# Cached attention: key blocks and score rows turned by products with the identity, not in transpose mode

**Profiler page.** How to read it: one execution, slowest core, us unless ns; L and a number is a source line. 1 busy time by engine, 2 the same in 40 slices (tenths; PEclk the granted TensorE clock), 3 DMA queues, 4 the chain that set the end, 5 groups by cost and what they waited for, 6 DMA issues and landing times.

```text
span 1775.4 us, 18999 instructions
## 1 busy us (share of the span) xinstructions
PE 1523.5 (86%) x7304; PEld 860.4 (48%) x7304; DVE 625.4 (35%) x1352; ACT 317.3 (18%) x663; POOL 129.5 (7%) x118
## 2 busy tenths in 40 slices
PE   4999998878969849999599999888897993999990
PEld 2455556545544524444244655655655451544440
DVE  1142133764663311111332404456466442111116
ACT  1001012332310101111111000333232010111112
POOL 0000100010000050000200010010000005000002
PEclk9999997787979869999799999877797995999995
DMA  8038443455542459998802302453562324999974
GB/s 290 0 120 240 126 138 114 143 145 128 110 153 72 143 200 343 370 372 324 289 18 72 124 6 83 109 181 120 129 143 76 117 101 183 333 364 367 369 268 172
DMA packets 135949, 317.58 MB, mean 179 GB/s; under 512 B 51396, under 2 KB 81604, under 8 KB 114756
## 3 DMA queue, kind: packets, MB, share of 16 engines
q1 hardware_dynamic: 106688, 187.44, 31.5%
q0 software_dynamic: 12672, 86.51, 15.7%
q10 hardware_dynamic: 16516, 42.63, 6.2%
HBM read 267.35 MB, written 49.19 MB: 178 GB/s over the span
## 4 chain that ended last, share of the span: by engine, by line
PE 62%; issue 16%; DVE 12%; DMA 5%; POOL 2%; ACT 2%; POOLq 0%; SPq 0%; DVEq 0%; ACTq 0%
PE ps L1712 20%; PE ps L2042 7%; PE ps L1998 6%; PE ps L2059 3%; PE ps L1816 3%; DVE ring L1073 3%; PE ps L1715 2%; PE ps L1779 2%; DVE z L1073 2%; DMA kbuf<-in_cache_k,idx_k 2%; PE ps L1761 1%; PE ps L1798 1%; PE ps L1745 1%; DMA ring<-in_w_in 1%; PE ps L1939 1%
## 5 line engine op out<-in xcount | busy, mean ns | idle before, releaser
L1712 PE MATMUL ps<-ring,xT 128*128 128x512 f32 (+1 forms) x896 | 370.9, 574 | 7.5 <-DMA ring<-in_w_in 6.8
L2042 PE MATMUL ps<-ring,z 128*128 128x512 f32 x608 | 272.2, 601 | 1.9 <-ACT z L814 1.9
L1712 PEld LDWEIGHTS ps<-ring,xT 128*128 128x128 f32 x896 | 171.3, 193 | 194.8 <-issue 182.0
L2042 PEld LDWEIGHTS ps<-ring,z 128*128 128x128 f32 x608 | 114.6, 194 | 133.2 <-issue 132.4
L814 ACT ACTIVATE ring<-ps 128x512 f32<-128x512 f32 (+2 forms) x186 | 96.1, 539 | 391.7 <-PE ps L1816 202.3
L814 ACT ACTIVATE z<-ps 128x512 f32<-128x512 f32 (+2 forms) x154 | 79.9, 543 | 454.0 <-PE ps L2042 250.6
L1073 DVE TENSOR_TENSOR z<-ps,vbuf 128x512 f32<-128x512 f32 (+3 forms) x84 | 47.6, 570 | 311.9 <-PE ps L1712 265.9
L2059 PE MATMUL ps<-ring,z 128*128 128x512 f32 x304 | 136.9, 593 | 2.3 <-DVE z L1569 2.3
L1073 DVE TENSOR_TENSOR z<-z,ps 128x256 f32<-128x256 f32 (+1 forms) x40 | 16.5, 412 | 294.7 <-ACT z L814 294.6
L1998 PE MATMUL ps<-ring,xT 128*128 128x512 f32 x256 | 112.0, 595 | 0.0
L1816 PE MATMUL ps<-tab,kbuf 128*128 128x128 f32 x512 | 98.4, 325 | 9.6 <-DMA kbuf<-in_cache_k,idx_k 4.5
(11 more groups left out here) (243 smaller groups left out, 1596.6 us busy)
## 6 DMA issues: line engine op xcount, KB each, us to landing
ring<-in_w SPq DMA_DIRECT2D x114, 1024.0 KB, 8.6
ring<-in_w_in SPq DMA_DIRECT2D x12, 2048.0 KB, 8.7
z<-expert_rows ACTq DMA_DIRECT2D x38, 512.0 KB, 9.0
expert_rows<-z ACTq DMA_DIRECT2D x38, 512.0 KB, 8.5
expert_rows<-zero SPq DMA_DIRECT2D x1, 12288.0 KB, 53.7
ring<-in_w_out SPq DMA_DIRECT2D x4, 2048.0 KB, 11.0
vbuf<-in_b_in SPq DMA_DIRECT2D x2, 1670.0 KB, 15.2
ring<-in_w_in SPq DMA_DIRECT2D x2, 1072.0 KB, 6.0
```

The lines of the kernel that those rows point to most:

```text
L1712: m = mm(ps[0:n, i % 4, 0:w], xTv[:, k, t * P:t * P + n], slab[at % 3][:, k, 0:w], start=(k == 0), stop=(k == KD - 1))
L2042: m = mm(ps[:, 2 + s, :].rearrange("p (w f) -> p w f", w=2), xgT[s][:, q, :], w13[s][:, :, q, :], start=(q == 0), stop=(q == KD - 1))
```

**Timings so far.**

| what | value |
|---|---|
| time, median of 3 runs | 1773.46 us (1771.76 to 1773.74) |
| the profiled execution's own time | 1777.24 us |
| span of the profile | 1775.4 us |
| TensorE products and turns, busy | 1523.5 us, 86% of the span |
| VectorE busy | 625.4 us, 35% |
| ScalarE busy | 317.3 us, 18% |
| granted TensorE clock over the span | 0.886 |
| granted clock, 240 to 480 us, mean of twelve 20 us stretches | 0.815 |
| granted clock, 1100 to 1340 us, the same | 0.815 |
| share of the chain that ended last: TensorE, VectorE | 62%, 12% |
| share of that chain in the key turns (L1816) | 3% |

**Reference program.**

```python
def fox_sample(q, k, v, logf, k_past, v_past, lf_past):
    ...
    suffix = (lax.cumsum(lf_past, axis=1, reverse=True) - lf_past).transpose(0, 2, 1)
    cn = jnp.cumsum(logf, axis=1).transpose(0, 2, 1)
    lp = jnp.einsum('bqhd,bkhd->bhqk', q, k_past) * scale + cn[..., :, None] + suffix[..., None, :]
    ln = jnp.einsum('bqhd,bkhd->bhqk', q, k) * scale + cn[..., :, None] - cn[..., None, :]
    ...
    p = jax.nn.softmax(jnp.concatenate([lp, ln], -1), -1)
    n_past = k_past.shape[1]
    return (jnp.einsum('bhqk,bkhd->bqhd', p[..., :n_past], v_past)
            + jnp.einsum('bhqk,bkhd->bqhd', p[..., n_past:], v))
```

**Patch.** Both places in the cached attention that call TensorE's transpose (`tr`) call an ordinary product (`mm`) instead, with the same stationary operand, the same identity as the moving operand and the same place in PSUM. No wait, no order and no other turn of the kernel changes (`turn_x`, `turn_qk`, the turns of the prompt's attention and of the experts stay as they are).

```diff
@@ turn_scores
                 for r in range(4):
-                    m = tr(ps[:, 2, r * P:(r + 1) * P], srow[j % 2][:, r * P:(r + 1) * P], idn)
+                    m = mm(ps[:, 2, r * P:(r + 1) * P], srow[j % 2][:, r * P:(r + 1) * P], idn, start=True, stop=True)
                 m.then_inc(e_s, 1)
@@ cache_step
                     for a in range(4):
-                        m = tr(ps[:, 0, a * P:(a + 1) * P], kv[:, g // 2 * 4 + a, g % 2 * P:(g % 2 + 1) * P], idn)
+                        m = mm(ps[:, 0, a * P:(a + 1) * P], kv[:, g // 2 * 4 + a, g % 2 * P:(g % 2 + 1) * P], idn, start=True, stop=True)
                     m.then_inc(e_kps, 1)
```

**After the run.** The edit cost 1.7% of the run time.

The changed kernel takes 1800.46 us (median of 4 runs, 1794.70 to 1803.93) against 1772.61 us before: ratio 1.0168, 95% interval 1.0118 to 1.0219. It is slower, by 1.2 to 2.2%.

A forecast was written before the change was run, and what follows sets the result against it. No single engine was taken as the bound of the stage, with TensorE busy 205.67 of 240 us in the second layer. Of 91 us added work some 50 would land, less some 25 regained: net plus 24, 1797 us, range 1758 to 1832.

The forecast's parts named there:

- the direction: Sign of the whole change: slower, at a chance of 0.64; faster by over 0.2% had 0.29, within 0.2% 0.07.
- Growth of a group: Cached attention: four turns made products grow by about four more instruction spacings, 0.52 us at full clock, 0.96 at half.
- The work of all groups: 128 key and 16 score groups, 144 x about 0.63 us, add 91 us of TensorE work.
- seven groups in ten at full clock: Key groups at 0.77 us each, between 0.66 and 1.04 us, so about seven in ten run at full clock.
- The part of that work that lands on the end: By the key turns' share of the chain of waits, about 53 of 98.4 us, some 50 us lengthen the kernel.
- What the clock gives back: In the changed stage, a quarter to a third of the slow time is regained, worth some 25 us.
- The strongest other side: Products hold TensorE at 2.4 GHz: about 70 us back against 50 added, 1753 us; faster by over 0.2% had 0.29.
- Why the clock rose at all: After stretches with little work TensorE runs at 0.50; longer groups fill part of these holes and may keep the clock up.

**Why the prediction was right.**

The main cause of the slower time is that a product on f32 is two instructions where a turn is one. A group of four goes from 0.66 to 1.16 us at full clock and from 1.11 to 2.07 us at half clock, in 144 groups. With the turns kept but each issued twice, eight instructions in a group, it takes 1.09 and 1.97 us, so most of the growth is the doubled number. That run took 1786.70 us (ratio 1.0076, 1.0045 to 1.0106), where the changed kernel beside it took 1797.94 us (1.0133); in the first comparison the changed kernel took 1800.46 us (1.0168). By the ratios of that comparison the doubling alone accounts for 0.76 of 1.33%; what is left is taken up below. With products on only half of the blocks and the other half not turned at all, four instructions in a group, the kernel took 1778.65 us (ratio 1.0035, 0.9986 to 1.0085), which can't be told from before.

The range held, and so did the direction and the growth of a group; that the forecast came within 4 us of the time is partly luck, since two terms of its sum were off by about as much in opposite directions.

Point by point:

- Growth of a group, forecast as 0.52 us at full clock and 0.96 us at half from the spacing of a product of similar shape: measured 0.50 us, and 0.96 us (2.07 less 1.11). Right.
- The work of all groups, forecast as 91 us at the clock mix of before. The forecast took 0.63 us a group on the average; with its seven groups in ten at full clock it comes to 0.65 us, and 94 us in all. The two lines grew by 69.3 us, since the changed kernel ran more of its groups at full clock. The 22 us between are an estimate of what the groups themselves got back from the clock.
- The part of that work that lands on the end, forecast as 50 of the 91 us, from the key turns' share of the chain of waits before: too small. It would need 41 us to disappear in idle time, and TensorE lost only 17.2 us of it. The share of the chain that a line holds is no measure of what more work in the same place will cost: in the two mixer stretches the key turns hold 10.0% and 10.2% of the chain before, about 53 us (of 263.2 and 261.4 us), and 23.1% and 21.6% after, about 123 us (of 274.3 and 273.9 us).
- What the clock gives back, forecast as 25 us: too small as well. The other lines of TensorE shrank by 30.5 us, 28.5 us of it in the mixers, where the granted clock rose from 0.80 to 0.87; with the 22 us of the groups themselves it is some 52 us. The two errors of about 25 us each cancelled: forecast 91 - 41 - 25, found about 91 - 17 - 52, by the spans 21.6 us.
- The strongest other side, that ordinary products hold the clock at 2.4 GHz where turns let it go to 1.2 GHz, for 1753 us: wrong. Doubled turns without a product have 0.88 and 0.87 in the mixers, the level of the products; half the products have 0.81 and 0.80, the level of the turns before. The Trainium skill ("TensorE: Matmul & The Clock Gate", Part 4: PE-mode transpose) says that transpose-mode work doesn't count as TensorE activity in the same way; these runs show no such difference for f32 turns of 128x128.
- Why the clock rose at all: forecast as longer groups filling part of the idle time. That more TensorE work raises the clock is shown: besides the doubled turns, a run that put 44 spare turns a layer in front of some of TensorE's waits, and left the groups alone, had a ratio of 0.9924 (0.9876 to 0.9973) and a clock over the span of 0.899 against 0.885 in the median. That it does so by filling idle time is not shown. Idle time in the mixers fell by 17.2 us with the products and by 12.6 us with the doubled turns, but in the trace of the spare turns it stayed (79.7 to 80.5 us), while the second layer's clock was 0.84 against 0.80 and the first layer's 0.80 as before.

The remainder between the doubled turns (+0.8%) and the products (+1.3 to 1.7%) goes with a product instruction that is slower even one for one: eight of them take 1.16 us against 1.09 us for eight turns at full clock, 2.07 against 1.97 us at half clock, and four take 0.71 against 0.66 us. Over all groups that is 8.0 us of TensorE's busy time (181.4 against 173.4 us), and the medians are 11.2 us apart. The weight load of a product is listed with 192 ns in the median, that of the same turn with 141 ns; that the load is what makes the instruction longer was not tested.

**What to carry to other kernels.**

In f32, turn a 128x128 block in transpose mode: the product with the identity needs twice the instructions, and nothing came back for it by itself. To cost work that is added to a busy engine that takes its instructions in order, count it in full and subtract the idle time that it can fill and the clock that it regains, each from its own rows; the line's present share of the chain is no measure for it. Where a stage has waits and a granted clock near 0.8, spare work in the waits is worth a try: here 88 spare turns, listed with 15.4 us, went with a time 0.3 to 1.2% shorter. How they did it is open.

**What the runs showed of the hardware.**

- Between f32 turns and products of 128x128 blocks the clock followed the amount of TensorE work, not its kind: with four instructions in a group 0.80 to 0.81 in the mixers, for turns and for products; with eight 0.86 to 0.88, for both.
- A TensorE that is busy throughout is not yet one at full clock. Behind a wait of 2.8 us it ran for some 20 us at 0.50 with no pause, in the kernel before as with products, until the value products (L1798) of the cached attention. The second layer after, in 20 us stretches:

```profile
1260.00:1280.00 20.00, 13.63 (x121) 0.83 0.38 147
1280.00:1300.00 20.00, 20.00 (x123) 0.50 0.23 66
1300.00:1320.00 20.00, 17.76 (x146) 0.99 1.04 174
```

- The weight load ahead of an f32 product of a 128x128 block is listed longer than that of a turn of the same block, 192 against 141 ns in the median. It does not hold for every turn: those of the experts' tokens (L2034 in the kernel before), which read every eighth column, are listed with 191 ns. The rows are the weight loads of the key turns in the changed kernel, the same with doubled turns, and those of the experts' tokens:

```profile
L1816 PEld LDWEIGHTS ps<-tab,kbuf x1024: 186/192/338, 252.6 to 1354.7; 128*128 128x128 f32 x171
```

```profile
L1816 PEld LDWEIGHTS ps<-tab,kbuf x1024: 137/141/231, 251.6 to 1348.3; 128*128 128x128 f32 x171
```

```profile
L2034 PEld LDWEIGHTS ps<-tab,z x304: 185/191/226, 646.2 to 1712.9; 128*128 128x128 f32 x152
```
